# A hybrid attention and conv-FFN block on eight cores: V's scaling and the convolution's halo copies move from GpSimd to VectorE

## The chip, the cores and the metric

The kernel runs on all 8 cores of one Trainium2 chip. Each core computes half of one of the four sequences, as interleaved segments of 512 positions, with no exchange between the cores. The metric is the device time of the slowest core, in microseconds (us). A core has five engines that run their own instruction streams and meet at semaphores: TensorE (PE, matmuls), VectorE (DVE), ScalarE (ACT), GpSimd (POOL) and SyncE (SP, which here issues every DMA).

## The reference, cut to what matters

```
h = RMSNorm(x);  z = h @ W_in                       # u_a, v_a, q, k, v, forget logits
A = spatial_gating(gelu(u_a), gelu(v_a))            # 128-position blocks
c = cumsum(log_sigmoid(f_logit))                    # per head
B = softmax(q k^T / sqrt(64) + c[t] - c[s], s <= t) @ v     # 8 heads of 64
x = x + concat(A, B) @ W_out
a = RMSNorm(x) @ W_up                               # 2 x 2816 columns
a = causal depthwise conv, width 3, + bias
x = x + (silu(g) * val) @ W_down                    # g, val = halves of a
out = RMSNorm(x)
```

Sizes: 4 sequences of 8192 positions, model width 1024, float32 in and out.

## The kernel before, in words

**The front** (to about 980 us) computes the input projection and the gating heads for all 16 segments and stores K, V, Q and part A to memory. A short middle part computes the two positions ahead of each segment, which the convolution needs (the halo). After it the **back half** does the rest for 8 segments, i = 0 to 7, each of 512 queries.

**Attention.** For each segment i and each pair of heads hp it walks over the 8i + 8 key blocks of 128 keys: one *step* a block, 1152 steps in all. Scores come out transposed (keys on partitions), ScalarE takes the exponential into PT (L790), and PE multiplies PT with V (L1418). The forget term is split: exp(c[t] - c[s]) is exp of a difference to a reference position, and the part that depends on the key is multiplied into V. Two references are used, one for queries 0 to 255 of the segment and one for queries 256 to 511, so V is scaled twice: VP[0] and VP[1]. This is done by *chunks* of four key blocks (128 x 520 in bf16), 288 chunks, in `values(n)`: DVE makes VP[0] (L1029) and POOL makes VP[1] (L1188). Each is issued V_AHEAD = 5 steps ahead of the chunk, into one of three buffers, and waits for the weights WG, for V's DMA, and for PE to be done with the chunk three before.

**Linear work.** Between the steps, PE does the rest of the block for the segments, cut into jobs that a planner (`Plan`) lists in one order: transposes (OT, T), output projection (WO), up-projection (UP), down-projection (DN). Its `fin` table gives for each job the step by which it should be done, so the order of instructions on every engine is fixed when the program is built. Jobs use PSUM banks 6 and 7 by turns. A segment has 22 pairs of UP jobs, each pair being the gate half and the value half of 128 of the 2816 columns.

**One UP job** u: PE fills a bank (L1501), ACT copies it to AG[u % 4], columns 2 to 513 (L766), POOL copies the halo, the two positions ahead, into columns 0 and 1 (L1206), and DVE does the three taps of the convolution into Y: L1128 on columns 2 to 513 (it needs no halo), L1132 on columns 1 to 512 and L1135 on 0 to 511. ACT takes the tanh, and DVE forms the gate in two instructions (L1082, L1085), which write ACTT. There are four AG and four Y buffers; ACT's copy into one waits until the gate or tap that read it is done. X receives WO's and DN's results at L1076.

The functions that the change touches, and what calls them:

Of the kernel before, what the change touches and what calls it, by code (L numbers as in the profile page):

```python
# [10 lines left out]
ALU = mybir.AluOpType  # L11
# [146 lines left out]
def build_nc():  # L158
# [16 lines left out]
    fr, st = Front(), Steps()  # L175
    plan = Plan(st, st.last[3] + 5, ("OT", NS - 1, 0, 0))
    NST = st.n
    NPT, NKR, NVR, NPR, NQR = 6, 4, 4, 3, 3
    PV_LAG = 2
    V_AHEAD, WGE_AHEAD, WGD_AHEAD = 5, 8, 11  # L180

    with contextlib.ExitStack() as es:
# [17 lines left out]
        AHALO = T("AHALO", [128, NCH, 2, NT], F32)  # L200
# [70 lines left out]
        VR = [T("VR%d" % i, [128, 4 * VW], BF16) for i in range(NVR)]  # L271
        VP = [[T("VP%d_%d" % (r, i), [128, 4 * VW], BF16) for i in range(NPR)] for r in range(2)]
        QR = [T("QR%d" % i, [128, SEG], BF16) for i in range(NQR)]
        PT = [T("PT%d" % i, [128, 2, SEG], BF16) for i in range(NPT)]
        WG = [T("WG%d" % i, [128, 2, NB, 2], F32) for i in range(2)]
# [34 lines left out]
        s_v = [S("v_in%d" % i) for i in range(NVR)]  # L310
# [491 lines left out]
        def vector_engine(v):  # L802
# [219 lines left out]
            def values(n):  # L1022
                s0, i, hp, kb = st.chunks[n]
                m = 4 * i + hp
                v.wait_ge(s_wg, m + 1)
                v.wait_ge(s_v[n % NVR], 16 * (n // NVR + 1))
                if n >= NPR:
                    v.wait_ge(s_pv, st.chunks[n - NPR][0] + 4)
                v.tensor_tensor(out=VP[0][n % NPR][:, :].rearrange("p (b c) -> p b c", b=8), in0=VR[n % NVR][:, :].rearrange("p (b c) -> p b c", b=8),  # L1029
                                in1=WG[m % 2][:, 0, kb:kb + 4, :].rearrange("p b e -> p (b e)").unsqueeze(2).to_broadcast([128, 8, 65]),  # L1030
                                op=ALU.mult).then_inc(s_vp[0], 1)

            def normalise(m):
                i, hp = m // 4, m % 4
# [52 lines left out]
            def linear(c):  # L1087
# [25 lines left out]
                elif kind == "AT":  # L1113
                    v.wait_ge(s_lf, c + 1)
                    at = bank(b)[:, 0:2 * NT].rearrange("p (a t) -> p a t", a=2)
                    v.tensor_scalar(out=AHALO[:, x, :, :], in0=at, scalar1=FLAG[:, 0:1], scalar2=None, op0=ALU.mult).then_inc(s_ah1, 1)
                    v.wait_ge(s_ah1, x + 1)
                    v.scalar_tensor_tensor(out=AHALO[:, x, :, 2:NT], in0=at[:, :, 0:NT - 2], scalar=FLAG[:, 1:2], in1=AHALO[:, x, :, 2:NT],
                                           op0=ALU.mult, op1=ALU.add).then_inc(e, 1)
                    v.wait_ge(e, c // 2 + 1)  # L1120
                    v.sem_inc(s_ahalo, 1)
                elif kind == "UP":
                    u = 44 * i + 2 * x + y
                    cj = y * NCH + x
                    v.wait_ge(e, c // 2 + 1)
                    if u >= 4:
                        v.wait_ge(s_actt, (u - 4) // 2 + 1)
                    v.tensor_scalar(out=Y[u % 4][:, :], in0=AG[u % 4][:, 2:514], scalar1=WC[:, cj, 2:3], scalar2=BC[:, cj:cj + 1],  # L1128
                                    op0=ALU.mult, op1=ALU.add).then_inc(s_c2, 1)
                    v.wait_ge(s_hal, u + 1)  # L1130
                    v.wait_ge(s_c2, u + 1)
                    v.scalar_tensor_tensor(out=Y[u % 4][:, :], in0=AG[u % 4][:, 1:513], scalar=WC[:, cj, 1:2], in1=Y[u % 4][:, :],  # L1132
                                           op0=ALU.mult, op1=ALU.add).then_inc(s_c1, 1)
                    v.wait_ge(s_c1, u + 1)
                    v.scalar_tensor_tensor(out=Y[u % 4][:, :], in0=AG[u % 4][:, 0:512], scalar=WC[:, cj, 0:1], in1=Y[u % 4][:, :],  # L1135
                                           op0=ALU.mult, op1=ALU.add).then_inc(s_c0, 1)
                    if y == 1 and x:
                        gate(22 * i + x - 1)
                    if i and x < 4 and y == 0:
                        final(i - 1, x)  # L1140
                elif kind == "DN":
                    if i == NS - 1 and x == 0 and y == 0:
                        gate(22 * i + 21)
                    add_x(c, X[i % 2][:, x, y * 512:(y + 1) * 512])
                    if i + 1 < NS and x == 2:
                        if y == 0:
                            norm_rs(i + 1)
                        else:
                            norm_back(i + 1, 0)
                            norm_back(i + 1, 1)  # L1150
                    if i + 1 < NS and x == 3:
                        norm_back(i + 1, 2 + y)
                elif kind == "T":
                    if i and x == 2:
                        final_rs(i - 1)
# [20 lines left out]
        def gpsimd_engine(p):  # L1176
            p.wait_ge(s_constdone, 1)
            p.sem_inc(s_adone, 1)
            p.wait_ge(s_adone, 4)

            def values(n):
                s0, i, hp, kb = st.chunks[n]
                m = 4 * i + hp
                p.wait_ge(s_wg, m + 1)
                p.wait_ge(s_v[n % NVR], 16 * (n // NVR + 1))
                if n >= NPR:
                    p.wait_ge(s_pv, st.chunks[n - NPR][0] + 4)
                p.tensor_tensor(out=VP[1][n % NPR][:, :].rearrange("p (b c) -> p b c", b=8), in0=VR[n % NVR][:, :].rearrange("p (b c) -> p b c", b=8),  # L1188
                                in1=WG[m % 2][:, 1, kb:kb + 4, :].rearrange("p b e -> p (b e)").unsqueeze(2).to_broadcast([128, 8, 65]),
                                op=ALU.mult).then_inc(s_vp[1], 1)  # L1190

            def halo(c):
                kind, i, x, y = plan.kinds[c]
                if kind != "UP":
                    return
                u = 44 * i + 2 * x + y
                if i == 0:
                    p.wait_ge(s_ahalo, x + 1)
                if u >= 4:
                    if y == 0:  # L1200
                        p.wait_ge(s_gt, u // 2 - 1)
                    else:
                        p.wait_ge(s_c0, u - 3)
                if x < 2 and y == 0:
                    p.wait_ge(s_lf, c + 1)
                p.tensor_copy(out=AG[u % 4][:, 0:2], in_=AHALO[:, x, y, 2 * i:2 * i + 2]).then_inc(s_hal, 1)  # L1206

            lin = 0
            for s in range(-V_AHEAD, NST + 1):
                if s + V_AHEAD in st.chunk_at:  # L1210
                    values(st.chunk_at[s + V_AHEAD])
                upto = plan.done_by(s, lin)
                for c in range(lin, upto):
                    halo(c)
                lin = upto
            for c in range(lin, plan.n):
                halo(c)


        def tensor_engine(pe):  # L1220
# [418 lines left out]
```

## Time and profile before

| | us |
|---|---|
| median of three timed runs (3205.63 to 3212.82) | 3206.65 |
| the profiled execution's own time | 3210.66 |
| its span, from first to last instruction, slowest core | 3209.1 |
| spans of the eight cores | 3167.6 to 3209.1 |
| PE busy | 2534.0 (79%) |
| DVE busy | 1946.9 (61%) |
| ACT busy | 1813.7 (57%) |
| POOL busy | 528.7 (16%) |

Busy is the time in which an engine had an instruction running; waiting is not busy. POOL's time is two kinds of instruction only: 288 scalings (382.7 us) and 352 halo copies (155.1 us). All of them lie in the back half. The shares are means over stages that differ, so the rows below are mostly of stretches.

### The profile page before, as it was taken

To read this page: it belongs to the slowest core of one execution; us is meant where nothing else is said; L and a number is where in the kernel's file an instruction comes from. 1 tells how busy PE (TensorE), PEld (TensorE's weight loads), DVE (VectorE), ACT (ScalarE), POOL (GpSimd) and SP (SyncE) were. 2 spreads that over 40 slices of the span, in tenths; PEclk is the share of its full clock that TensorE was granted. 3 is DMA by queue.
4 is the path that set the end of the run, shared out by engine and by line. 5 is a ranking of instruction groups with operands and counts; after the bars stand their busy time and mean duration, and the time that the engine had idled before them with its cause. 6 is when DMAs were issued, how large, how long until landed. Compare 5 with 4: busy or idle time off the path is not lost.

```text
span 3209.1 us, 66440 instructions; the slowest of 8 cores (3167.6 to 3209.1 us)
## 1 busy us (share of the span) xinstructions
PE 2534.0 (79%) x21326; PEld 1136.5 (35%) x21326; DVE 1946.9 (61%) x3452; ACT 1813.7 (57%) x2350; POOL 528.7 (16%) x644
## 2 busy tenths in 40 slices
PE   0666586657837878898898998889989989988866
PEld 0323232323424333333343343334333333433322
DVE  2534554456423677359738936973993796398485
ACT  2333344343205766677776777767777777766221
POOL 0000000000002222223222322322332232222010
PEclk9878787788857899999999999999999999999999
DMA  7363636443173332234325323431532443152230
GB/s 211 112 202 120 188 128 197 160 162 112 47 276 130 102 116 90 79 96 138 108 61 164 108 82 101 145 104 47 169 101 85 115 138 100 50 169 87 64 101 33
DMA packets 233837, 384.93 MB, mean 120 GB/s; under 512 B 18704, under 2 KB 181008, under 8 KB 230304
## 3 DMA queue, kind: packets, MB, share of 16 engines
q1 hardware_dynamic: 233504, 380.69, 37.2%
q8 instruction: 185, 3.03, 0.4%
q14 instruction: 148, 1.21, 0.1%
HBM read 319.15 MB, written 61.47 MB: 119 GB/s over the span
## 4 chain that ended last, share of the span: by engine, by line
PE 38%; DVE 31%; issue 15%; ACT 6%; DMA 5%; SPq 2%; DVEq 2%; ACTq 0%; PEldq 0%
PE PS L1511 9%; DVE Y L1132 7%; DVE Y L1128 7%; PE PS L1418 6%; PE PS L1398 6%; PE PS L1244 4%; PE PS L1459 4%; PE PS L1249 3%; DVE Y L1082 3%; PE PS L1501 3%; DMA WST<-w_up 2%; DVE VP L1029 2%; DVE ACTT L1085 2%; ACT DUMP L571 2%; ACT AG L766 1%
## 5 line engine op out<-in xcount | busy, mean ns | idle before, releaser
L790 ACT ACTIVATE PT<-PS 128x1024 bf16<-128x1024 f32 (+3 forms) x1152 | 1113.1, 995 | 310.5 <-PE PS L1398 256.9
L1501 PE MATMUL PS<-HT,WR 128*128 128x512 bf16 x2816 | 773.4, 394 | 154.7 <-ACT AG L766 106.0
L1188 POOL TENSOR_TENSOR VP<-VR,WG 128x520 bf16<-128x520 bf16 x288 | 382.7, 1329 | 1586.0 <-ACT WG L703 981.9
L1418 PE MATMUL PS<-VP,PT 128*128 128x65 bf16 x8832 | 485.6, 197 | 11.3 <-DVE OB L1047 10.5
L1398 PE MATMUL PS<-QR,KR 64*128 64x512 bf16 (+2 forms) x2304 | 452.6, 389 | 51.6 <-ACT PT L790 49.8
L1418 PEld LDWEIGHTS PS<-VP,PT 128*128 128x128 bf16 x8832 | 352.1, 99 | 257.7 <-issue 255.4
L766 ACT COPY AG<-PS 128x512 f32<-128x512 f32 x352 | 206.9, 594 | 338.7 <-DVE Y L1082 320.5
L1501 PEld LDWEIGHTS PS<-HT,WR 128*128 128x128 bf16 x2816 | 233.9, 100 | 376.8 <-issue 234.6
L1511 PE MATMUL PS<-WD,ACTT 128*128 128x512 bf16 x1408 | 351.3, 378 | 4.8 <-DVE ACTT L1085 4.8
L1206 POOL COPY AG<-AHALO 128x2 f32<-128x2 f32 x352 | 155.1, 456 | 1039.5 <-DVE Y L1082 744.7
L1128 DVE TENSOR_SCALAR Y<-AG,WC,BC 128x512 f32<-128x512 f32 x352 | 284.1, 807 | 54.5 <-ACT AG L766 45.6
L1244 PE MATMUL PS<-WIN,HTA 128*128 128x512 bf16 (+1 forms) x1600 | 288.1, 338 | 33.5 <-ACT VA L642 33.5
L1029 DVE TENSOR_TENSOR VP<-VR,WG 128x520 bf16<-128x520 bf16 x288 | 206.5, 717 | 176.8 <-PE PS L1418 167.0
L1398 PEld LDWEIGHTS PS<-QR,KR 64*128 64x128 bf16 x2304 | 114.1, 93 | 518.2 <-issue 512.6
L1132 DVE SCALAR_TENSOR_TENSOR Y<-AG,WC,Y 128x512 f32<-128x512 f32 x352 | 274.8, 781 | 37.4 <-DVE Y L1128 0.9
L1135 DVE SCALAR_TENSOR_TENSOR Y<-AG,WC,Y 128x512 f32<-128x512 f32 x352 | 271.0, 770 | 37.1 <-DVE Y L1132 0.5
L1076 DVE TENSOR_TENSOR X<-X,PS 128x512 f32<-128x512 f32 (+1 forms) x130 | 89.2, 686 | 298.5 <-PE PS L1511 186.6
L1229 PE MATMUL PS<-ident,HBA 128*128 128x128 bf16 x512 | 47.5, 248 | 265.0 <-DVE HBA L832 250.8
L1249 PE MATMUL PS<-HTA,WIN 128*128 128x512 bf16 x768 | 200.7, 415 | 4.1 <-DVE VSTG L924 2.7
L1244 PEld LDWEIGHTS PS<-WIN,HTA 128*128 128x128 bf16 x1600 | 129.0, 103 | 189.3 <-issue 85.6
L1511 PEld LDWEIGHTS PS<-WD,ACTT 128*128 128x128 bf16 x1408 | 118.2, 97 | 105.9 <-issue 7.4
L1459 PE MATMUL PS<-WR,OUTT 128*128 128x512 bf16 x512 | 141.7, 402 | 17.5 <-ACT OUTT L734 17.0
(155 smaller groups left out, 1949.9 us busy)
## 6 DMA issues: line engine op xcount, KB each, us to landing
WR<-wusc SPq DMA_DIRECT2D x176, 512.0 KB, 3.6
VR<-vsc SPq DMA_DIRECT2D x288, 130.0 KB, 2.5
KR<-ksc SPq DMA_DIRECT2D x288, 128.0 KB, 2.2
XA<-x SPq DMA_DIRECT2D x15, 2048.0 KB, 11.5
WST<-w_up SPq DMA_DIRECT2D x44, 512.0 KB, 7.5
WR<-wosc SPq DMA_DIRECT2D x16, 1024.0 KB, 4.9
X<-x SPq DMA_DIRECT2D x8, 2048.0 KB, 9.0
out<-X SPq DMA_DIRECT2D x32, 512.0 KB, 5.1
```

What stands on the lines that cost most here:

```text
L790: a.activation(out=PT[s % NPT][:, :, d * 128:512], in_=sc[:, :, d * 128:512], func=AF.Exp).then_inc(s_exp, 1)
L1029: v.tensor_tensor(out=VP[0][n % NPR][:, :].rearrange("p (b c) -> p b c", b=8), in0=VR[n % NVR][:, :].rearrange("p (b c) -> p b c", b=8), i ...
L1128: v.tensor_scalar(out=Y[u % 4][:, :], in0=AG[u % 4][:, 2:514], scalar1=WC[:, cj, 2:3], scalar2=BC[:, cj:cj + 1], op0=ALU.mult, op1=ALU.add ...
L1132: v.scalar_tensor_tensor(out=Y[u % 4][:, :], in0=AG[u % 4][:, 1:513], scalar=WC[:, cj, 1:2], in1=Y[u % 4][:, :], op0=ALU.mult, op1=ALU.add ...
L1135: v.scalar_tensor_tensor(out=Y[u % 4][:, :], in0=AG[u % 4][:, 0:512], scalar=WC[:, cj, 0:1], in1=Y[u % 4][:, :], op0=ALU.mult, op1=ALU.add ...
L1188: p.tensor_tensor(out=VP[1][n % NPR][:, :].rearrange("p (b c) -> p b c", b=8), in0=VR[n % NVR][:, :].rearrange("p (b c) -> p b c", b=8), i ...
L1244: i = pe.matmul(b[:, 0:w], lhsT=ht[:, k, t * 128:(t + 1) * 128], rhs=WIN[:, k, c0:c0 + w], start=(k == 0), stop=(k == 7))
L1249: i = pe.matmul(b, lhsT=WIN[:, k, c0:c0 + 128], rhs=ht[:, k, :], start=(k == 0), stop=(k == 7))
L1398: r = pe.matmul(PSUM[:, o + d * 128:o + 512], lhsT=KR[n % NKR][kr, (kb % 4) * 128:(kb % 4 + 1) * 128], rhs=QR[m % NQR][kr, d * 128:512], s ...
L1418: r = pe.matmul(PSUM[:, o:o + 65], lhsT=PT[s % NPT][:, e, q * 128:(q + 1) * 128], rhs=VP[q // 2][n % NPR][:, (kb % 4) * VW + 65 * e:(kb % ...
L1501: r = pe.matmul(b, lhsT=WR[:, q % 4, k * 256 + y * 128:k * 256 + (y + 1) * 128], rhs=HT[:, k, :], start=(k == 0), stop=(k == 7))
L1511: r = pe.matmul(b, lhsT=ACTT[:, k, x * 128:(x + 1) * 128], rhs=WD[:, k, y * 512:(y + 1) * 512], start=(k == 0), stop=(k == NCH - 1))
```

## The change

VectorE makes both VP[0] and VP[1], one right behind the other, and copies the halo ahead of the first tap. POOL has nothing left to do after the front. Semaphores keep their meaning: both VP semaphores and the halo's are now raised by DVE. The halo copy takes over the waits of the first tap.

```
-                v.tensor_tensor(out=VP[0][n % NPR][:, :].rearrange("p (b c) -> p b c", b=8), in0=VR[n % NVR][:, :].rearrange("p (b c) -> p b c", b=8),
-                                in1=WG[m % 2][:, 0, kb:kb + 4, :].rearrange("p b e -> p (b e)").unsqueeze(2).to_broadcast([128, 8, 65]),
-                                op=ALU.mult).then_inc(s_vp[0], 1)
+                for r in range(2):
+                    v.tensor_tensor(out=VP[r][n % NPR][:, :].rearrange("p (b c) -> p b c", b=8), in0=VR[n % NVR][:, :].rearrange("p (b c) -> p b c", b=8),
+                                    in1=WG[m % 2][:, r, kb:kb + 4, :].rearrange("p b e -> p (b e)").unsqueeze(2).to_broadcast([128, 8, 65]),
+                                    op=ALU.mult).then_inc(s_vp[r], 1)
...
-                    v.wait_ge(e, c // 2 + 1)
                     if u >= 4:
                         v.wait_ge(s_actt, (u - 4) // 2 + 1)
+                    v.wait_ge(e, c // 2 + 1)
+                    v.tensor_copy(out=AG[u % 4][:, 0:2], in_=AHALO[:, x, y, 2 * i:2 * i + 2]).then_inc(s_hal, 1)
                     v.tensor_scalar(out=Y[u % 4][:, :], in0=AG[u % 4][:, 2:514], scalar1=WC[:, cj, 2:3], scalar2=BC[:, cj:cj + 1],
...
-            def values(n):
...
-                p.tensor_tensor(out=VP[1][n % NPR][:, :].rearrange("p (b c) -> p b c", b=8), in0=VR[n % NVR][:, :].rearrange("p (b c) -> p b c", b=8),
...
-            def halo(c):
...
-                p.tensor_copy(out=AG[u % 4][:, 0:2], in_=AHALO[:, x, y, 2 * i:2 * i + 2]).then_inc(s_hal, 1)
...
```

DVE in a UP stretch, before: one pair of UP jobs of segment 2, with a scaling between.

```order
L1071 SCALAR_TENSOR_TENSOR X<-X,ST,GF 128x1024
L1029 TENSOR_TENSOR VP_1<-VR,WG 128x520 [waits wg_ready,v_in2,pv]
L1128 TENSOR_SCALAR Y<-AG,WC,BC 128x512 [waits lin_empty0,actt_ready]
L1132 SCALAR_TENSOR_TENSOR Y<-AG,WC,Y 128x512 [waits halo_in,tap2]
L1135 SCALAR_TENSOR_TENSOR Y<-AG,WC,Y 128x512 [waits tap1]
L1082 SCALAR_TENSOR_TENSOR Y<-AG,Y 128x512 [waits tanh_ready,tap0]
L1085 TENSOR_TENSOR ACTT<-Y 128x512 [waits gate]
```

The same place after.

```order
L1072 SCALAR_TENSOR_TENSOR X<-X,ST,GF 128x1024
L1030 TENSOR_TENSOR VP_1<-VR,WG 128x520 [waits wg_ready,v_in2,pv]
L1030 TENSOR_TENSOR VP_1<-VR,WG 128x520
L1129 COPY AG<-AHALO 128x2 [waits actt_ready,lin_empty0]
L1130 TENSOR_SCALAR Y<-AG,WC,BC 128x512
L1134 SCALAR_TENSOR_TENSOR Y<-AG,WC,Y 128x512 [waits halo_in,tap2]
L1137 SCALAR_TENSOR_TENSOR Y<-AG,WC,Y 128x512 [waits tap1]
L1083 SCALAR_TENSOR_TENSOR Y<-AG,Y 128x512 [waits tanh_ready,tap0]
L1086 TENSOR_TENSOR ACTT<-Y 128x512 [waits gate]
```

Two instructions are new: the second scaling, which has no wait, and the halo copy, which carries the tap's waits. The tap behind it has none.

DVE at the end of a down-projection, before (OB is the normalised attention, the second L1061 writes what PE transposes next).

```order
L1042 TENSOR_SCALAR ST<-PS 128x8 [waits pv,ob_ready]
L1044 RECIPROCAL ST<-ST 128x8 [waits den_ready]
L1047 TENSOR_TENSOR OB<-PS,ST 128x2x128 [waits den_ready]
L1047 TENSOR_TENSOR OB<-PS,ST 128x2x128
L1029 TENSOR_TENSOR VP_0<-VR,WG 128x520 [waits wg_ready,v_in2,pv]
L1076 TENSOR_TENSOR X<-X,PS 128x512 [waits lin_full]
L1061 SCALAR_TENSOR_TENSOR Y<-X,ST,G 128x1024 [waits actt_ready]
```

The same place after.

```order
L1043 TENSOR_SCALAR ST<-PS 128x8 [waits pv,ob_ready]
L1045 RECIPROCAL ST<-ST 128x8 [waits den_ready]
L1048 TENSOR_TENSOR OB<-PS,ST 128x2x128 [waits den_ready]
L1048 TENSOR_TENSOR OB<-PS,ST 128x2x128
L1030 TENSOR_TENSOR VP_0<-VR,WG 128x520 [waits wg_ready,v_in2,pv]
L1030 TENSOR_TENSOR VP_0<-VR,WG 128x520
L1077 TENSOR_TENSOR X<-X,PS 128x512 [waits lin_full]
L1062 SCALAR_TENSOR_TENSOR Y<-X,ST,G 128x1024 [waits actt_ready]
```

The second scaling stands ahead of the addition to X. The orders on PE, ACT and SP are unchanged.

## Rows read from the trace of the kernel before

**Rows 1.** The page: engine, busy us, share of span, instructions.

```profile
PE 2534.0 (79%) x21326; PEld 1136.5 (35%) x21326; DVE 1946.9 (61%) x3452; ACT 1813.7 (57%) x2350; POOL 528.7 (16%) x644
```

**Rows 2.** Window, length, busy us of PE, PEld, DVE, ACT, POOL; clock, DMA.

```profile
1414.80:1581.70 166.90, 145.25 (x1294) 61.08 (x1291) 153.74 (x222) 121.64 (x165) 50.45 (x66) 0.98 0.44 138
1303.70:1414.80 111.10, 106.78 (x974) 46.14 (x973) 39.07 (x84) 79.76 (x93) 23.89 (x19) 0.95 0.22 63
1084.50:1303.70 219.20, 170.62 (x1731) 77.99 (x1727) 164.92 (x279) 138.06 (x179) 49.84 (x70) 0.93 0.32 102
3026.00:3160.00 134.00, 93.53 (x363) 36.86 (x361) 119.63 (x178) 35.28 (x66) 16.88 (x42) 0.90 0.28 87
```

**Rows 3.** Who waited for whom, 1415 to 1582: total us, times, longest.

```profile
ACT AG L766 <- DVE Y L1082: 36.8, 20, 4.1
PE PS L1501 <- ACT AG L766: 10.4, 10, 2.8
DVE Y L1128 <- ACT AG L766: 5.4, 1, 5.4
```

**Rows 4.** In order of time, 2001 to 2006: start us, us, engine, line.

```profile
2001.22 0.69 DVE L1085 TENSOR_TENSOR ACTT<-Y 128x512 bf16<-128x512 f32 x1
2001.25 0.82 POOL L1206 COPY AG<-AHALO 128x2 f32<-128x2 f32 x2 [6.70 <-DVE Y L1082]
2001.69 1.95 ACT L790 ACTIVATE PT<-PS 128x1024 bf16<-128x1024 f32 x2
2002.02 1.34 DVE L1128 TENSOR_SCALAR Y<-AG,WC,BC 128x512 f32<-128x512 f32 x1
2002.04 1.05 POOL L1188 TENSOR_TENSOR VP<-VR,WG 128x520 bf16<-128x520 bf16 x1
2003.47 0.75 DVE L1132 SCALAR_TENSOR_TENSOR Y<-AG,WC,Y 128x512 f32<-128x512 f32 x1
2003.51 0.61 ACT L766 COPY AG<-PS 128x512 f32<-128x512 f32 x1
2004.32 0.75 DVE L1135 SCALAR_TENSOR_TENSOR Y<-AG,WC,Y 128x512 f32<-128x512 f32 x1
2004.99 0.69 DVE L1029 TENSOR_TENSOR VP<-VR,WG 128x520 bf16<-128x520 bf16 x1
2005.60 0.54 DVE L1128 TENSOR_SCALAR Y<-AG,WC,BC 128x512 f32<-128x512 f32 x1
```

**Rows 5.** L1128 by window: six UP stretches' sum, then the last stretch.

```profile
sum 995.70, DVE 225.90; mean DVE 37.65
...
3026.00:3160.00 134.00, 23.92 (x44) 0.90 0.28 87
```

**Rows 6.** L1132, then L1135, same six stretches, their sums.

```profile
sum 995.70, DVE 208.03; mean DVE 34.67
...
sum 995.70, DVE 201.62; mean DVE 33.60
```

**Rows 7.** L1029 in the same six stretches: first, last, sum.

```profile
1414.80:1581.70 166.90, 16.20 (x24) 0.98 0.44 138
...
2798.70:2963.00 164.30, 14.54 (x21) 0.98 0.41 131
sum 995.70, DVE 96.02; mean DVE 16.00
```

**Rows 8.** Small instructions of DVE, 35 to 37 us, in order of time.

```profile
35.27 0.71 DVE L858 CAST WMZ<-XA 128x16 bf16<-128x16 f32 x8
36.25 0.17 DVE L825 TENSOR_SCALAR ST<-ST 128x4 f32<-128x4 f32 x1 [0.27 <-DVE WMZ L858]
36.52 0.17 DVE L812 TENSOR_SCALAR ST<-ST 128x4 int32<-128x4 int32 x1
```

**Rows 9.** In order of time, end of a down-projection: DVE, then PE.

```profile
1677.05 0.69 DVE L1029 TENSOR_TENSOR VP<-VR,WG 128x520 bf16<-128x520 bf16 x1
1677.66 0.68 DVE L1076 TENSOR_TENSOR X<-X,PS 128x512 f32<-128x512 f32 x1
...
1678.59 0.22 PE L1468 MATMUL PS<-ident,Y 128*128 128x128 bf16 x1 [1.01 <-DVE X L1076]
```

More of the change, by code:

```diff
@@ L1179, in gpsimd_engine @@
             p.wait_ge(s_adone, 4)
-            def values(n):
[L1182 to L1187, printed above, removed]
-                p.tensor_tensor(out=VP[1][n % NPR][:, :].rearrange("p (b c) -> p b c", b=8), in0=VR[n % NVR][:, :].rearrange("p (b c) -> p b c", b=8),
-                                in1=WG[m % 2][:, 1, kb:kb + 4, :].rearrange("p b e -> p (b e)").unsqueeze(2).to_broadcast([128, 8, 65]),
-                                op=ALU.mult).then_inc(s_vp[1], 1)
-            def halo(c):
[L1193 to L1205, printed above, removed]
-                p.tensor_copy(out=AG[u % 4][:, 0:2], in_=AHALO[:, x, y, 2 * i:2 * i + 2]).then_inc(s_hal, 1)
[L1208 to L1217, printed above, removed]
         def tensor_engine(pe):
```

## The prediction

> **What bounds the kernel now.** I read the page's busy lines first. VectorE (DVE) is busy for 61% of the span and GpSimd (POOL) for 16% [rows 1]; taken alone this says that DVE has room for POOL's work. The average misleads, so the second view is the busy time by stretch [rows 2]. From about 1084 us on, the kernel alternates between up-projection stretches (22 pairs of UP jobs beside attention steps) and the rest (down-projection, output projection, transposes). In the UP stretch 1414.8 to 1581.7 DVE is busy 153.74 of 166.90 us, TensorE (PE) only 145.25; in the stretch between two of them (1303.7 to 1414.8) it is the reverse, PE 106.78 of 111.10 and DVE 39.07. So DVE sets the pace in UP stretches, PE elsewhere.
>
> The third view, who waited for whom in that UP stretch, confirms it [rows 3]: ScalarE's copy into AG waits 36.8 us for DVE's gate, and PE then 10.4 us for that copy to free a bank; DVE's own wait for it is 5.4 us, and that in one piece at the stretch's start. The chain is DVE, then ACT, then PE.
>
> The fourth view is DVE and POOL in order of time in one pair of UP jobs [rows 4]. DVE starts each instruction at, or just before, the end of the last. One row stands out: the tap L1128 takes 1.34 us at 2002.02, and 0.54 us at 2005.60, the same shape both times. Beside the long one POOL runs its scaling of V from 2002.04 for 1.05 us. DVE finishes 0.27 us after POOL. The POOL instruction does not run beside DVE's: it holds it up. So the work that looks free on POOL is partly paid on DVE already.
>
> That is what the Trainium skill says in "SBUF — State Buffer", section "SBUF: two separate sides": VectorE and GpSimd share one port pair by an exclusive lock, whichever starts first holds it for the whole instruction. The trace agrees on this row. By the rule all of this waiting goes when POOL falls silent, which is also what I take below.
>
> **Removed: the stretching.** In the six UP stretches with attention beside them (the 1st, of 1084.5, and the last, without attention, apart) L1128 takes 225.90 us in 6 x 44 = 264 instructions; without POOL's multiply (from 3026 on) 44 take 23.92, or 0.544 each [rows 5]. 225.90 - 264 x 0.544 = 82.3 us of stretch. The other two taps take 208.03 and 201.62 [rows 6] against 0.75 each when alone [rows 4], 264 x 0.75 = 198.0: 10.0 and 3.6 us. DVE's own scaling has 96.02 us in 138 [rows 7] against 0.69: 0.8 us. Sum about 97 us, all of it on the engine that sets the pace, so I count all as regained: -97.
>
> **Added: the second scaling.** It runs right behind the first with no wait of its own. In a row the cost is the distance from start to start, not the duration: the scaling starts at 2004.99 and the next instruction at 2005.60 [rows 4], 0.61 us. The six stretches hold 24, 23, 23, 23, 24 and 21 of them, 138 [rows 7]: 138 x 0.61 = +84. The other 150 lie elsewhere. PE never waits for either scaling in the trace of before, as no such row is among its waits; they are issued five attention steps ahead, several us, and 0.61 more changes nothing there.
>
> **Added: the halo copies.** The trace has no two-element copy on DVE. The nearest is a run of eight copies of 16 elements, 0.71 us in all with the last lasting 0.17: (0.71 - 0.17)/7 = 0.077 us from one start to the next [rows 8]. The tap behind the halo copy waits for nothing new (it starts at column 2 of AG), and the second tap's wait for the halo falls 0.6 us later, when the copy is long done. I take 0.077. The lower end is 0.02, nearly hidden in issue; the upper 0.27, the distance of small instructions each of which waits for the one before [rows 8]. 264 x 0.077 = +20.
>
> The skill's "VectorE: DVE Perf Modes", section on the TRN2 errata, gives 58 cycles plus the elements at 0.96 GHz, 0.06 us for this copy, so by that page the 264 would come to 16 us instead of 20, as an estimate. In the same place it warns that many small instructions pay the fixed cost each time, which speaks against this half of the change. No run here has the copy yet.
>
> Six stretches: -97 + 84 + 20 = +7.5 us.
>
> **The other stretches.** The first UP stretch (1084.5) holds 70 POOL instructions, 44 halos and 26 or 27 scalings, but DVE is busy only 164.92 of 219.20 [rows 2]. At DVE's pace: -16 (the mean of the six) + 26 x 0.61 + 44 x 0.077 = +3.3; as DVE is not the bound throughout, I take half, +1.7. The last UP stretch (3026) has DVE 119.63 busy of 134.00, halos and no scalings, so nothing to regain: 44 x 0.077 = +3.4. In the seven stretches where PE sets the pace there are some 120 scalings; DVE's idle time hides them (72 us idle of 111), with one exception: at each end of a down-projection a scaling stands between the normalising of attention and the last addition to X. At 1677.05 it runs, the addition follows at 1677.66, and PE's next transpose waits 1.01 us for that chain [rows 9]. The second scaling puts 0.61 more there: 7 x 0.61 = +4.3.
>
> **Sum**: +7.5 + 1.7 + 3.4 + 4.3 = +17 us. The profiled execution took 3210.66 (span 3209.1, the rest launch), so 3227.6 for such a one; the median shown, 3206.65, lies 4.0 below it, which gives 3223.6, rounded 3223, or 0.5% slower. Bounds: halo at 0.02 for 308 copies takes 18 us off; halo at 0.27 adds 59.
>
> **Rivals.**
> *Faster: the halo copies hide.* Should a two-element copy cost 0.02, the last scaling of a stage find its slack at the boundaries (0 instead of 4.3), and the first stretch give nothing or a little back, the sum is -97 + 84 + 5 + 1 + 0 = -7, so 3200, and with a scaling that costs 0.59 instead of 0.61 some 3197. The point from which it decides is the copy's price: under 0.03 the exchange of 97 for 84 wins. For it: the copy is eight times smaller than the one measured. Against: 0.077 looks like a fixed cost, not one by elements. Chance 0.12.
> *Slower: ScalarE becomes late.* The regained 0.8 us a pair makes DVE ask for the second copy of a pair sooner. Behind a released copy ScalarE first does two exponentials (1.95 us), then the second copy, which ends at 2004.12 [rows 4]. Unstretched, DVE would come for it 0.65 (0.54 and the gap of 0.11 behind the tap) + 0.85 + 0.67 us after its tap's start at 2002.02, at 2004.19: a margin of 0.07 us. Where no scaling of DVE's lies between, a copy that comes later makes DVE wait, which it hardly does now. If half of the 97 is lost this way: 3223 + 48 = 3271; if a quarter, 3247. For it: ScalarE waits in order behind PE. Against: it is itself waiting 36.8 us for DVE in a stretch, so it has slack to be early. Chance 0.17, centre 3247.
> *Slower: a dependent copy.* If the halo copy is fully exposed, 0.27 each, 308 x 0.19 = +59, 3282. Against: nothing right behind it needs it. Chance 0.05.
> *The stretch isn't caused by POOL.* Then nothing is regained and the sum is 97 higher, 3320: L1128 would stay at 0.82 on average. The one row of 3026 at 0.544 and the pairing in rows 4 speak against it; chance 0.03.
>
> **How the numbers follow.** My forecast has 0.63, with 3208 to 3238 as its own range (halo between 0.04 and 0.11, boundary between 0 and 8 us). Within 0.2% (about what a measurement of this kernel can tell from no change) means 3200.2 to 3213.1: a fifth of my forecast's chance lies there (0.13) and half of the first rival's (0.06): 0.19. Faster by more: the other half of that rival, and 0.05 out of my forecast's chance for what I don't see: 0.11. Slower: 0.70. The range of 3201 to 3250 leaves out about a tenth at each end.
>
> **What would show it.** In the profile after: L1130 (the first tap) at 0.54 us on average and the other taps at 0.75, none over 1 us. Two scalings 0.61 apart. The halo copy with its start 0.06 to 0.08 ahead of the tap. A UP stretch within 2 us of 166 and DVE's share in it still above 90%. DVE's busy total up by about 200 for the scalings and down by about 115 for the stretch. If DVE shows idle time ahead of L1130 for ScalarE's copy, the second rival is at work. If UP stretches are under 163 us, the copy is cheaper than I took it; if over 175, it or the ScalarE rival costs more. PE waiting for a scaling would prove the hidden-elsewhere step wrong.

## The result and the profile after

The changed kernel takes 3218.41 us (median of 13 executions) against 3208.62 for the kernel before (13). The ratio is 1.0031, 95% interval 1.0018 to 1.0045: **about 10 us slower**, between 6 and 14. The forecast was 17 us slower, with 3223 as the time and 3201 to 3250 as the range. Some executions of every kernel here ran longer, with the cores of one die at a lower granted clock; all ratios and stretch sums leave them out, so that experiments 2, 3 and 8 have one execution each and no ratio, and the row marked * below is of four cores.

The page after, its busy line, answers to [rows 1]:

```profile
span 3214.3 us, 64807 instructions; the slowest of 8 cores (3187.7 to 3214.3 us)
...
PE 2490.3 (77%) x20962; PEld 1132.9 (35%) x21326; DVE 2013.2 (63%) x4092; ACT 1812.9 (56%) x2350; POOL 0.2 (0%) x4
```

GpSimd's 528 us of busy time are gone and VectorE has only 66 more. Both are poor guides: while GpSimd's multiply held one of VectorE's instructions up, that instruction counted as busy, and most of VectorE's new work takes the place of such time.

The costliest instructions of VectorE after, whole span (columns: busy us, mean ns, idle time ahead and what ended it):

```profile
L1030 DVE TENSOR_TENSOR VP<-VR,WG 128x520 bf16<-128x520 bf16 x576 | 376.0, 695 | 167.0 <-PE PS L1382 155.5 <-DVE AHALO L1119 6.0 <-DMA VR<-vsc 3.8
L1134 DVE SCALAR_TENSOR_TENSOR Y<-AG,WC,Y 128x512 f32<-128x512 f32 x352 | 264.6, 752 | 38.4 <-DVE Y L1130 2.3
L1137 DVE SCALAR_TENSOR_TENSOR Y<-AG,WC,Y 128x512 f32<-128x512 f32 x352 | 264.4, 751 | 37.1 <-DVE Y L1134 0.5
L1130 DVE TENSOR_SCALAR Y<-AG,WC,BC 128x512 f32<-128x512 f32 x352 | 190.7, 542 | 0.0
...
L1129 DVE COPY AG<-AHALO 128x2 f32<-128x2 f32 x352 | 57.8, 164 | 51.6 <-ACT AG L766 38.2 <-DVE ACTT L1086 12.2 <-DVE AHALO L1119 1.0
```

The first tap (L1130, before L1128) is at 542 ns on average and the other two at 752 and 751: the stretch of [rows 5, 6] is gone. The wait for ScalarE's copy, 38.2 us, is now ahead of the halo copy, as that took over the wait. New in the view is an idle time of 12.2 us, in 69 pieces, that the gate's second instruction (L1086) ends.

One pair of UP jobs after, in order of time, VectorE, the counterpart of [rows 4]:

```profile
2002.27 0.68 DVE L1083 SCALAR_TENSOR_TENSOR Y<-AG,Y 128x512 f32<-128x512 f32 x1
2003.06 0.69 DVE L1086 TENSOR_TENSOR ACTT<-Y 128x512 bf16<-128x512 f32 x1
2003.93 0.17 DVE L1129 COPY AG<-AHALO 128x2 f32<-128x2 f32 x1 [0.17 <-DVE ACTT L1086]
2004.00 0.54 DVE L1130 TENSOR_SCALAR Y<-AG,WC,BC 128x512 f32<-128x512 f32 x1
2004.65 0.75 DVE L1134 SCALAR_TENSOR_TENSOR Y<-AG,WC,Y 128x512 f32<-128x512 f32 x1
2005.51 0.75 DVE L1137 SCALAR_TENSOR_TENSOR Y<-AG,WC,Y 128x512 f32<-128x512 f32 x1
2006.17 1.30 DVE L1030 TENSOR_TENSOR VP<-VR,WG 128x520 bf16<-128x520 bf16 x2
2007.39 0.16 DVE L1129 COPY AG<-AHALO 128x2 f32<-128x2 f32 x1
2007.46 0.54 DVE L1130 TENSOR_SCALAR Y<-AG,WC,BC 128x512 f32<-128x512 f32 x1
```

The tap follows its halo copy by 0.07 us, both times. The two scalings take 1.22 from start to next start, 0.61 each. But behind the gate the copy starts at 2003.93, 0.87 after L1086, where the tap alone started 0.80 after it before (2001.22 to 2002.02 in [rows 4]). Of each of the 69 idle pieces of 0.17 us in the view above 0.07 is new, 4.8 us in all, and I had not counted it.

**Where the time went, by stretch.** Each profiled core was cut at the first taps: a UP stretch runs from its first tap to its last, the rest from there to the next. Medians over the cores of one profile each, us, with the experiments below:

| kernel | first UP stretch | UP stretches 1 to 6 | last UP stretch | rest between (7) |
|---|---|---|---|---|
| before | 212.6 | 972.7 | 130.3 | 753.6 |
| changed | 213.2 | 977.3 | 135.0 | 758.5 |
| both scalings on VectorE, halos on GpSimd | 210.7 | 956.5 | 130.7 | 761.3 |
| halos on VectorE, scalings as before | 219.2 | 993.3 | 134.6 | 756.3 |
| changed, halos in the gaps | 211.1 | 967.6 | 131.8 | 758.5 |
| no second scaling | 209.8 | 886.3 | 130.3 | 757.7 |
| GpSimd's scaling twice | 223.2 | 1059.2 | 130.3 | 752.3 |
| halos in gaps, second scaling late * | 210.0 | 961.6 | 131.8 | 757.6 |
| changed, waits in the old order | 213.6 | 975.5 | 133.7 | 759.3 |
| halos in gaps, old order of waits | 212.1 | 964.7 | 130.4 | 759.2 |
| both scalings on VectorE, second late | 210.4 | 951.9 | 130.0 | 755.0 |

From before to changed: +0.6, +4.6, +4.7, +4.9 = +14.8 us in these parts, by one profile each; the timed difference is 10 with an interval of 6 to 14. How far each column can be trusted is seen from the spread over cores. The last UP stretch agrees within 0.1 us. The sum of stretches 1 to 6 has 972.6 to 973.2 before and 976.8 to 978.4 after, so a difference of one us in it can't be read. The first has 212.0 to 215.4 before and 212.4 to 213.6 after, so its +0.6 says nothing. The time up to the first tap (1046 to 1085 us from core to core) and stretches in which TensorE's granted clock was lower blur the sum.

In UP stretches 1 to 6 every instruction of VectorE can be charged with the time from its start to the next start (one core before, one after): scalings 84.5 to 167.2 (+82.7), first tap 250.0 to 167.4 (-82.6), second 230.8 to 221.3 (-9.6), third 176.4 to 173.0 (-3.4), the weights' small instructions and the final norm -4.5, halo copies +18.3, the gate's second instruction +3.2, all else +0.5. Charged this way the parts must add up to the measured +4.6, idle time included; the list says where the time went, not what caused it.

### The profile page after: what moved, and what is told of

Same layout as the page of the kernel before. It is cut to its first block, busy times and chain, and to the rows that moved or that the text cites. A ratio compares the mean times of both kernels' runs of the same rounds, so it can differ in the third digit from the quotient of the medians.

```text
span 3214.3 us, 64807 instructions; the slowest of 8 cores (3187.7 to 3214.3 us)
## 1 busy us (share of the span) xinstructions
PE 2490.3 (77%) x20962; PEld 1132.9 (35%) x21326; DVE 2013.2 (63%) x4092; ACT 1812.9 (56%) x2350; POOL 0.2 (0%) x4
## 4 chain that ended last, share of the span: by engine, by line
PE 40%; DVE 27%; issue 16%; ACT 7%; DMA 6%; SPq 2%; DVEq 1%; ACTq 0%; PEldq 0%
PE PS L1475 9%; PE PS L1362 6%; PE PS L1382 6%; DVE Y L1134 6%; PE PS L1465 4%; PE PS L1208 4%; DVE VP L1030 4%; PE PS L1423 4%; DVE Y L1130 4%; PE PS L1213 3%; DVE Y L1083 3%; ACT PT L790 3%; DMA WST<-w_up 2%; ACT DUMP L571 2%; DMA WST<-w_in 1%
## 5 line engine op out<-in xcount | busy, mean ns | idle before, releaser
L1465 PE MATMUL PS<-HT,WR 128*128 128x512 bf16 x2633 | 730.3, 393 | 174.5 <-ACT AG L766 116.0
L1030 DVE TENSOR_TENSOR VP<-VR,WG 128x520 bf16<-128x520 bf16 x576 | 376.0, 695 | 167.0 <-PE PS L1382 155.5
L1475 PE MATMUL PS<-WD,ACTT 128*128 128x512 bf16 x1330 | 337.5, 380 | 9.6 <-DVE ACTT L1086 3.1
L1208 PE MATMUL PS<-WIN,HTA 128*128 128x512 bf16 (+1 forms) x1568 | 277.1, 331 | 42.0 <-ACT VA L642 40.6
L1134 DVE SCALAR_TENSOR_TENSOR Y<-AG,WC,Y 128x512 f32<-128x512 f32 x352 | 264.6, 752 | 38.4 <-DVE Y L1130 2.3
L1137 DVE SCALAR_TENSOR_TENSOR Y<-AG,WC,Y 128x512 f32<-128x512 f32 x352 | 264.4, 751 | 37.1 <-DVE Y L1134 0.5
L1130 DVE TENSOR_SCALAR Y<-AG,WC,BC 128x512 f32<-128x512 f32 x352 | 190.7, 542 | 0.0
L1423 PE MATMUL PS<-WR,OUTT 128*128 128x512 bf16 x475 | 134.1, 404 | 15.5 <-ACT OUTT L734 13.4
L1193 PEld LDWEIGHTS PS<-ident,HBA 128*128 128x128 bf16 x512 | 39.0, 112 | 291.8 <-issue 287.7
L588 ACT CAST WBF<-WST 128x2048 bf16<-128x2048 f32 x37 | 70.4, 1902 | 116.5 <-DMA WST<-w_up 70.7
```

The lines of the kernel that those rows point to most:

```text
L1030: v.tensor_tensor(out=VP[r][n % NPR][:, :].rearrange("p (b c) -> p b c", b=8), in0=VR[n % NVR][:, :].rearrange("p (b c) -> p b c", b=8), i ...
L1208: i = pe.matmul(b[:, 0:w], lhsT=ht[:, k, t * 128:(t + 1) * 128], rhs=WIN[:, k, c0:c0 + w], start=(k == 0), stop=(k == 7))
L1423: r = pe.matmul(b, lhsT=OUTT[:, k, y * 128:(y + 1) * 128], rhs=w[:, k, :], start=(k == 0), stop=(k == 7))
L1465: r = pe.matmul(b, lhsT=WR[:, q % 4, k * 256 + y * 128:k * 256 + (y + 1) * 128], rhs=HT[:, k, :], start=(k == 0), stop=(k == 7))
L1475: r = pe.matmul(b, lhsT=ACTT[:, k, x * 128:(x + 1) * 128], rhs=WD[:, k, y * 512:(y + 1) * 512], start=(k == 0), stop=(k == NCH - 1))
```

## Experiments

**1. The scalings alone.** Both scalings on VectorE, the halo copies stay where they were.

```
-                v.tensor_tensor(out=VP[0][n % NPR]...
+                for r in range(2):
+                    v.tensor_tensor(out=VP[r][n % NPR]...
...
-            def values(n):        # GpSimd's, with its call
```

> Half of the change: both scalings on VectorE, the halo copies stay on GpSimd. Additive theory: the profile after shows the scalings' exchange at 82.7 - 100.1 = -17.4 us in the six UP stretches (1 to 6), about 0 in the last, about -5 in the first, and +5 in the rest (boundaries), so the whole is 10 to 17 us faster than before (ratio 0.995 to 0.997) and about 27 faster than the changed kernel; first tap at 0.54 us. Rival, that GpSimd's halo copies hold VectorE too once it runs closer behind them, or that ScalarE is late: ratio 1.000 or above, with taps over 0.6 us on average or idle time of VectorE ahead of L1128.

Measured: 3191.15 us median, ratio **0.995** (0.993 to 0.9969), 16 us faster than before. UP stretches 1 to 6: 956.5 against 972.7, -16.2, the exchange of -100.1 for +82.7 (-17.4) to about a us. The first stretch gave 1.9 us instead of 5, and the rest between took 7.7 more instead of 5. VectorE in these stretches and between (1403 to 2943 us):

```profile
L1030 DVE TENSOR_TENSOR VP<-VR,WG 128x520 bf16<-128x520 bf16 x450 | 293.8, 694 | 128.9 <-PE PS L1406 127.7 <-DVE ST L817 0.9 <-issue 0.3
L1133 DVE SCALAR_TENSOR_TENSOR Y<-AG,WC,Y 128x512 f32<-128x512 f32 x264 | 198.4, 752 | 28.2 <-DVE Y L1129 0.9
L1136 DVE SCALAR_TENSOR_TENSOR Y<-AG,WC,Y 128x512 f32<-128x512 f32 x264 | 198.4, 751 | 27.9 <-DVE Y L1133 0.5
L1129 DVE TENSOR_SCALAR Y<-AG,WC,BC 128x512 f32<-128x512 f32 x264 | 143.3, 543 | 23.6 <-ACT AG L766 18.3
```

All taps run at their undisturbed length although GpSimd still makes 352 halo copies. So the multiply stretches the taps, not the copies, and this half of the change is a gain. The rival falls.

**2. The halo copies alone.** The edit swaps the two waits ahead of them, as the whole change does.

```
-                    v.wait_ge(e, c // 2 + 1)
                     if u >= 4:
                         v.wait_ge(s_actt, (u - 4) // 2 + 1)
+                    v.wait_ge(e, c // 2 + 1)
+                    v.tensor_copy(out=AG[u % 4][:, 0:2], in_=AHALO[:, x, y, 2 * i:2 * i + 2]).then_inc(s_hal, 1)
...
-            def halo(c):          # GpSimd's, with its loop
```

> The other half: halo copies on VectorE, the second scaling stays on GpSimd. Additive theory: the exchange of scalings is as before, 0; the copies add 18.3 + 3.7 us in UP stretches 1 to 6, 4.6 in the last, 3.5 in the first: 27 to 32 us slower than before (ratio 1.009), stretch of the first tap as before (mean 0.8 us). If the halves are not additive (a halo copy can itself be held by GpSimd's multiply, or can take the stretch on itself) the ratio lies off 1.009 by more than 0.003.

Measured: 3238.71 us in one execution, 32 above the median before. UP stretches 1 to 6: 993.3, +20.6; the last +4.3; the first +6.6. With experiment 1: -16.2 + 20.6 = +4.4 in stretches 1 to 6, where the whole change gave +4.6. The halves add. One expectation missed, that the first tap stays long: it is at its base, and others are long in its place.

```profile
L1136 DVE SCALAR_TENSOR_TENSOR Y<-AG,WC,Y 128x512 f32<-128x512 f32 x264 | 227.9, 863 | 29.3 <-DVE Y L1133 2.3
L1133 DVE SCALAR_TENSOR_TENSOR Y<-AG,WC,Y 128x512 f32<-128x512 f32 x264 | 217.4, 824 | 28.5 <-DVE Y L1129 1.4
...
L1129 DVE TENSOR_SCALAR Y<-AG,WC,BC 128x512 f32<-128x512 f32 x264 | 143.4, 543 | 0.0
L1085 DVE TENSOR_TENSOR ACTT<-Y 128x512 bf16<-128x512 f32 x131 | 107.1, 818 | 13.7
```

GpSimd's multiply no longer starts behind its halo copies, at the same moment as the first tap, but anywhere; what it holds now are the instructions with two inputs in SBUF, the second and third tap and the gate.

**3. The suspected cost taken away.** The kernel before without GpSimd's scaling and the waits for it. TensorE reads VP[0] for both halves, so the output is not the reference's.

```
-                p.tensor_tensor(out=VP[1][n % NPR]...      # GpSimd's values(n), with its call
...
-                    pe.wait_ge(s_vp[1], n + 1)
...
-                                      rhs=VP[q // 2][n % NPR]...
+                                      rhs=VP[0][n % NPR]...
```

> Takes the suspected cost away: the kernel before with GpSimd's scaling left out; TensorE reads the first scaled V for both halves (the output is not the reference's), so the second reference's weights are not applied. GpSimd still copies halos. Theory (GpSimd's multiply holds VectorE for about 100 us in UP stretches 1 to 6 and some 10 in the first): 100 to 120 us faster than before, ratio 0.963 to 0.969, first tap 0.54 us. Rival (the long taps come from something else, as DMA or ScalarE): ratio 1.000 and the taps stay at 0.8 us.

Measured: 3112.66 us in one execution, 94 below the median before, where 100 to 120 was expected. The taps are at their base, in all six stretches:

```profile
L1130 DVE SCALAR_TENSOR_TENSOR Y<-AG,WC,Y 128x512 f32<-128x512 f32 x264 | 198.4, 751 | 27.5
L1133 DVE SCALAR_TENSOR_TENSOR Y<-AG,WC,Y 128x512 f32<-128x512 f32 x264 | 198.3, 751 | 27.6
...
L1126 DVE TENSOR_SCALAR Y<-AG,WC,BC 128x512 f32<-128x512 f32 x264 | 143.1, 542 | 33.7 <-ACT AG L765 27.8 <-DVE ACTT L1083 0.5
```

UP stretches 1 to 6 lose 86.4 us of the 100 that the stretching had cost. VectorE's wait for ScalarE's copy is 27.8 us where it was 18.7 in the same stretches before, which is 9 us of the 14 that did not come. The long taps come from GpSimd's multiply. With it the kernel takes 94 us more, for work that looked hidden.

**4. The suspected cost doubled.** GpSimd scales twice, first into a scratch tile.

```
+                p.tensor_tensor(out=SCR[n % 2]..., in0=VR[n % NVR]..., in1=WG[m % 2][:, 1, kb:kb + 4, :]..., op=ALU.mult).then_inc(s_scr, 1)
                 p.tensor_tensor(out=VP[1][n % NPR]...
```

> Doubles the suspected cost: GpSimd makes its scaling twice, first into a scratch tile, then into VP[1]; else the kernel before. Theory (while GpSimd multiplies, a VectorE instruction that starts is held until it ends): slower, by about as much again as the 100 us of stretch if the second multiply catches an instruction of VectorE too (ratio 1.025 to 1.04), and the mean of the first tap goes from 0.81 toward 1.0 us or that of the others rises from 0.78. Rival (GpSimd's work costs VectorE nothing): ratio 1.000.

Measured: 3298.86 us, ratio **1.0284** (1.0245 to 1.0323), 91 us slower; UP stretches 1 to 6 +86.5. Without, once and twice the multiply: 886, 973, 1059 us. Each costs the same 86. Between the first and the last of the six stretches the first tap is at 904 ns on average (856 before) and the second at 1016 (788). In order of time:

```profile
2015.60 0.69 DVE L1031 TENSOR_TENSOR VP<-VR,WG 128x520 bf16<-128x520 bf16 x1
2015.69 1.52 POOL L1192 TENSOR_TENSOR SCR<-VR,WG 128x520 bf16<-128x520 bf16 x1
2016.21 1.28 DVE L1130 TENSOR_SCALAR Y<-AG,WC,BC 128x512 f32<-128x512 f32 x1
2017.17 1.23 POOL L1195 TENSOR_TENSOR VP<-VR,WG 128x520 bf16<-128x520 bf16 x1
2017.59 1.35 DVE L1134 SCALAR_TENSOR_TENSOR Y<-AG,WC,Y 128x512 f32<-128x512 f32 x1
```

The engines go by turns: the tap ends at 2017.49, 0.28 after the first multiply's end at 2017.21, and the next tap, started at 2017.59, ends at 2018.94, 0.54 after the second multiply's end (2018.40). The first multiply is long as well, 1.52 us: VectorE's own scaling (2015.60) was running when it started.

**5. The halo copies in VectorE's gaps.** As the changed kernel, but each copy stands where VectorE waits for its own last result.

```
+                    if y == 0 and x >= 2:
+                        v.wait_ge(s_gt, u // 2 - 1)
+                        halo(u, 0)
                     if u >= 4:
                         v.wait_ge(s_actt, (u - 4) // 2 + 1)
                     v.wait_ge(e, c // 2 + 1)
-                    v.tensor_copy(out=AG[u % 4][:, 0:2], ...
+                    if y == 0 and x < 2:
+                        halo(u, 0)
                     v.tensor_scalar(out=Y[u % 4][:, :], in0=AG[u % 4][:, 2:514], ...
+                    if y == 0:
+                        if u >= 4:
+                            v.wait_ge(s_c0, u - 2)
+                        halo(u + 1, 1)
```

> As the changed kernel, but the halo copies stand where VectorE waits for its own last result: that of the gate half ahead of the wait for the gate's second instruction, that of the value half between the first two taps of the gate half. Theory (a copy costs 0.07 us of issue and, for the gate half, another 0.07 behind a wait, and both fit into gaps that are there anyway): 22 us less in UP stretches 1 to 6, 4.6 less in the last, 3.5 in the first, so some 25 to 30 us faster than the changed kernel, and 10 to 17 faster than before (ratio 0.995 to 0.997). Rival (the copy lengthens whatever it stands beside, gap or not): as the changed kernel, 1.003.

Measured: ratio 0.9988 (0.9968 to 1.0008), 14 us below the changed kernel, about half of what was expected, and by this interval not to be told from the kernel before. Stretches 1 to 6 gave 9.7 us instead of 22, the last 3.2 instead of 4.6. The copies of the value half are free: 2001.24 after a tap at 2000.78, the second tap at 2001.43, 0.65 as without a copy:

```profile
1999.91 0.69 DVE L1086 TENSOR_TENSOR ACTT<-Y 128x512 bf16<-128x512 f32 x1
2000.52 0.16 DVE L1127 COPY AG<-AHALO 128x2 f32<-128x2 f32 x1
2000.78 0.55 DVE L1137 TENSOR_SCALAR Y<-AG,WC,BC 128x512 f32<-128x512 f32 x1
2001.24 0.16 DVE L1127 COPY AG<-AHALO 128x2 f32<-128x2 f32 x1
2001.43 0.75 DVE L1145 SCALAR_TENSOR_TENSOR Y<-AG,WC,Y 128x512 f32<-128x512 f32 x1
```

Those of the gate half are not: the tap still starts 0.87 after L1086. That pointed to the waits, not the copy. (Where a scaling lies between gate and tap there is no gap, and the copy costs its 0.07: at 2030.99 behind a scaling, with the tap at 2031.06.)

**6. The order of two waits.** The change had also swapped them: the wait for ScalarE's copy, long fulfilled, now stood behind the one for the gate, which blocks.

```
+                    v.wait_ge(e, c // 2 + 1)
                     if u >= 4:
                         v.wait_ge(s_actt, (u - 4) // 2 + 1)
-                    v.wait_ge(e, c // 2 + 1)
```

> The changed kernel with its two waits ahead of the halo copy put back in the order of before: first for ScalarE's copy, then for the gate. In the changed kernel VectorE starts 0.87 us after the gate's second instruction where it started 0.80 after it before. Theory A (the wait that stands second costs 0.07 of its own once the first has been waited out): 0.80 again, 3.7 us less in UP stretches 1 to 6, 1.3 less in the last, 5 to 6 in all; ratio to before 1.001 to 1.002, against 1.003 for the changed kernel. Theory B (the 0.07 belongs to the copy, as an instruction with a wait of its own): 0.87 as in the changed kernel, the sums of the UP stretches unchanged.

Measured: ratio 1.0017 (0.9996 to 1.0039), 3215.6 us. The time alone cannot tell it from the changed kernel; the profile can. The last UP stretch, where all eight cores agree within 0.1 us, goes from 135.0 to 133.7, the 1.3 of theory A, and the copy starts at 0.79 or 0.80 again:

```profile
3046.24 0.69 DVE L1086 TENSOR_TENSOR ACTT<-Y 128x512 bf16<-128x512 f32 x1
3047.04 0.17 DVE L1129 COPY AG<-AHALO 128x2 f32<-128x2 f32 x1
3047.12 0.54 DVE L1130 TENSOR_SCALAR Y<-AG,WC,BC 128x512 f32<-128x512 f32 x1
```

Stretches 1 to 6 gave 1.8 us of the 3.7, by medians; the cores lie between 974.0 and 975.6, so between half and nearly all of it.

**7. Both: copies in the gaps, waits in the old order.**

```
+                    v.wait_ge(e, c // 2 + 1)
                     if u >= 4:
                         v.wait_ge(s_actt, (u - 4) // 2 + 1)
-                    v.wait_ge(e, c // 2 + 1)
                     if y == 0 and x < 2:
                         halo(u, 0)
```

> The kernel with halo copies in VectorE's gaps, with the order of the two waits put back as well. In that kernel the value half's copy already costs nothing (0.46 + 0.19 = 0.65 us from the first tap to the second, as without it), while the gate half's tap starts at 0.87 behind the gate. Theory A: 0.80, so the copy is free in that gap too; UP stretches 1 to 6 some 4 to 5 us shorter than in that kernel (967.6), about 963. Theory B (the copy's own semaphore or issue delays what waits behind it): 0.87, and 967 to 968.

Measured: ratio **0.9978** (0.9968 to 0.9989), 7 us faster than before, with GpSimd idle. The last UP stretch is 130.4 us, that of before without any halo copy on VectorE (130.3): there both kinds of copy are free.

```profile
3044.40 0.69 DVE L1086 TENSOR_TENSOR ACTT<-Y 128x512 bf16<-128x512 f32 x1
3045.01 0.16 DVE L1127 COPY AG<-AHALO 128x2 f32<-128x2 f32 x1
3045.20 0.55 DVE L1137 TENSOR_SCALAR Y<-AG,WC,BC 128x512 f32<-128x512 f32 x1
```

In stretches 1 to 6, 964.7: less than the 4 to 5 expected came (2.9). That is still 8 us above experiment 1 (956.5), which leaves the copies on GpSimd.

**8. The boundary.** To test the term at the end of a down-projection, the second scaling was issued behind the linear jobs of its step, first on top of the kernel of experiment 5.

```
                 if s + V_AHEAD in st.chunk_at:
-                    values(st.chunk_at[s + V_AHEAD])
+                    values(st.chunk_at[s + V_AHEAD], [0])
...
                     linear(lin)
                     lin += 1
+                if s + V_AHEAD in st.chunk_at:
+                    values(st.chunk_at[s + V_AHEAD], [1])
```

> As the kernel with the halo copies in the gaps, and the second scaling issued behind the linear jobs of its step instead of ahead of them. At the end of a down-projection the addition to X then no longer waits for it. Theory: the 0.6 us at each of seven boundaries come back, with the lower granted clock that a longer stall of TensorE there can bring: 4 to 8 us faster than the kernel with halos in gaps, 14 to 24 faster than before (ratio 0.9925 to 0.9955). Rival (what the boundary regains is lost elsewhere, because the scaling now falls behind a tap whose wait it blocks): no difference to that kernel, or slower.

Measured: 3190.96 us in one execution, 16 below the median before, inside the expected 14 to 24, but one execution decides nothing. By the profile the gain lies elsewhere than expected: on the same four cores the rest between the stretches was 757.6 against 758.4, no clear gain, and UP stretches 1 to 6 were 961.6 against 967.2, where none had been expected.

**9. The same move on experiment 1's kernel.**

> Both scalings on VectorE, halo copies on GpSimd as in the faster half of the change, and the second scaling issued behind the linear jobs of its step. In the kernel with halos in the gaps this move took 6 us off UP stretches 1 to 6 (967.6 to 961.6). Theory (the move spreads VectorE's work so that ScalarE and TensorE wait less): again about 6 us, UP stretches 1 to 6 at about 950 against 956.5, ratio to before 0.992 to 0.994. Rival (those 6 us came from the run's die at the lower clock or from the gaps): 956 to 957, ratio 0.995.

Measured: 3185.94 us, ratio **0.9935** (0.9922 to 0.9948): 21 us faster than before, the fastest kernel here. Stretches 1 to 6 lost 4.6 us (956.5 to 951.9) of the 6 expected, and the rest 6.3 (761.3 to 755.0), of which 2.8 in the stretch of the one boundary that waits. At the boundary that [rows 9] show, TensorE's wait was 1.01 us before, then, in the changed kernel:

```profile
1668.52 1.30 DVE L1030 TENSOR_TENSOR VP<-VR,WG 128x520 bf16<-128x520 bf16 x2
1669.73 0.68 DVE L1077 TENSOR_TENSOR X<-X,PS 128x512 f32<-128x512 f32 x1
...
1670.67 0.22 PE L1432 MATMUL PS<-ident,Y 128*128 128x128 bf16 x1 [1.63 <-DVE X L1077]
```

and with the second scaling late:

```profile
1668.34 0.69 DVE L1030 TENSOR_TENSOR VP<-VR,WG 128x520 bf16<-128x520 bf16 x1
1668.95 0.68 DVE L1077 TENSOR_TENSOR X<-X,PS 128x512 f32<-128x512 f32 x1
...
1669.88 0.22 PE L1458 MATMUL PS<-ident,Y 128*128 128x128 bf16 x1 [1.02 <-DVE X L1077]
```

The wait is as before again.

## Why the prediction held, and where it did not

The time, the sign and the range held: 3218 against 3223, and 10 us slower where 17 was the forecast. Part of that is luck, as one of the terms came from a step that failed. By its own steps:

- **What bounds.** Right. Of the 100 us of stretching on VectorE, 86 came off the UP stretches when the multiply was left out, 86 came on when it was doubled, and 264 small copies added 20.6.
- **Removed: the stretching, -97.** Right, measured -100.1 (with some 4 us on small instructions that I left out). That GpSimd's multiply is the cause is shown by taking it away (-86) and doubling it (+86). The prediction says that the row at 2002 agrees with the lock of the Trainium skill, "SBUF — State Buffer", section "SBUF: two separate sides". It does in that the two do not run together, but the tap stands there 0.02 us ahead of the multiply and is the one that is held, so these start times don't show that the first to start keeps the other out.
- **Added: the second scaling, +84.** Right, 82.7.
- **Added: the halo copies, +20.** Right in the term named: 18.3 in these stretches, 0.07 each, not 0.077 and far from 0.27. Missing was the 0.07 behind each gate that no scaling follows (+3.2 there, +1.3 in the last stretch), from the swapped waits. I had read in the order that the copy "takes over the waits" and not that their order had changed. Experiment 6 shows it in the last stretch to the tenth of a us.
- **Six stretches, +7.5.** +4.6. The misses of -3 and +3 above cancel, and the scaling and the copies came out 1.3 and 2 us lower than priced.
- **First stretch, +1.7**: +0.6, less than the cores of one kernel differ there, so the halving is not tested. **Last, +3.4**: +4.7, of which 3.1 is the copies and 1.3 the waits.
- **The boundaries, 7 x 0.61 = +4.3.** This step failed; that the rest between stretches grew by 4.9 is luck. TensorE's waits for the addition to X, from 1300 to 3030 us, before and after:

```profile
PE PS L1468 <- DVE X L1076: 4.2, 4, 2.0
```

```profile
PE PS L1432 <- DVE X L1077: 4.8, 4, 2.0
```

  Only one boundary waits longer, by the 0.62 I had priced; I had multiplied one boundary by seven without looking at the other six. At the longest wait, 1.98 us at 2235.4, no scaling stands ahead of the addition, and at others the scaling is done microseconds before it (started at 2506.49, the addition at 2511.27).

  Of the 4.9 us, 3.7 lie in the rest stretch with that one boundary (111.8 to 115.5 us). The lines are that stretch on two cores of the changed kernel, then on two of the kernel before (cut at whole tenths of a us; columns: length, busy us of PE, PEld, DVE, ACT, POOL, granted clock, DMA):

```profile
1568.00:1683.50 115.50, 107.14 (x957) 47.29 (x976) 50.59 (x106) 82.55 (x96) 0.00 (x0) 0.94 0.22 67
1543.40:1656.50 113.10, 106.07 (x975) 45.93 (x976) 50.51 (x106) 82.36 (x96) 0.00 (x0) 0.97 0.22 68
```

```profile
1577.90:1690.30 112.40, 106.26 (x974) 46.00 (x975) 41.09 (x86) 81.89 (x96) 23.77 (x18) 0.97 0.22 68
1563.70:1674.90 111.20, 103.44 (x957) 45.77 (x976) 41.13 (x87) 82.04 (x96) 23.78 (x18) 0.98 0.23 70
```

  All eight cores of the changed kernel have the wait of 1.62 or 1.63 us. Six of them take 115.5 or 115.6 us at a granted clock of 0.94, the other two 113.1 or 113.2 at 0.97. Before, all wait 1.01 or 1.02; four take 112.5 at 0.97 and four 111.2 at 0.98. At the same clock of 0.97 the change is thus 0.6 or 0.7 us, the wait itself. The rest goes with the clock, and part of the lower clock comes ahead of the wait, at the stretch's start, core 2 of the changed kernel:

```profile
1568.00:1576.00 8.00, 5.75 (x30) 2.01 (x31) 4.78 (x9) 4.19 (x5) 0.00 (x0) 0.57 0.27 97
```

  So the longer wait cannot be the whole cause of the lower clock. Over the kernels there is still a pattern: the five with both scalings ahead of the addition take 114.8 to 115.9 us here (the changed kernel, experiments 1, 5, 6 and 7), the six others 111.8 to 113.6. The second scaling at this place costs about 2.4 us by the means of the two groups, 0.6 of it as a wait. By what way the rest comes stays open, as does the growth elsewhere: experiment 3, with no second scaling at all, has +4.1 us in the rest, of which 0.6 lie here.
- **Rivals.** ScalarE late: not seen; VectorE's wait for its copy is 38.2 us after and was 45.6 before. The halo at 0.02, or at 0.27: neither. The stretch not from GpSimd: refuted.

VectorE's busy total rose by 66 us where I had said 85 (200 for the scalings, 115 back). Scalings in a row overlap by 0.08 us, and busy time counts that once, so they added about 170. The copies added 25, which that sum had left out. The taps and small instructions gave back about 125.

## What to carry to other kernels

GpSimd's work beside a VectorE that sets the pace is not free: look at how long VectorE's instructions take while GpSimd has one running, and price a move by that stretch (here 0.7 us regained for each 0.61 added). Take the parts of such a change apart: the large instruction was worth moving (0.995), the small ones were not (352 copies of two elements at 0.07 to 0.14 us on the critical engine), unless they stand in a gap that the engine leaves between dependent instructions. And put a wait that is long fulfilled ahead of one that blocks, not behind it (1.3 us in the last stretch here, too little to be seen in the whole time). Last, a stall priced at one boundary holds for that one: look at the others before multiplying.

## What the runs showed of the hardware

- A tap of VectorE's that starts well inside GpSimd's multiply ends only after it. The first tap, with one input in SBUF, goes from 0.54 us to 1.2 to 1.4 and ends 0.28 after the multiply. The second and third, with two inputs in SBUF, go from 0.75 to 1.35 to 1.6 (most of those held in experiments 2 and 4) and end 0.55 after it. Not all instructions are held: in the kernel before 25 additions to X and 34 normalisings, with one of their inputs in PSUM, start beside a running multiply and take 0.69 and 0.42 us as always.
- It goes the other way too. A scaling of VectorE's that starts up to 0.1 us before the multiply takes its 0.69 us, and the multiply, 1.05 us at its shortest, then takes 1.5 to 1.6.
- GpSimd's two-element copies hold nothing that can be seen: in experiment 1, 74 first taps and 157 scalings start beside one and take 0.55 and 0.69 us. The copies themselves take 0.5 us on average.
- The Trainium skill, "SBUF — State Buffer", section "SBUF: two separate sides", names a lock for the whole instruction, which VectorE's instructions take in a two-port mode, and with two SBUF inputs against a GpSimd one that reads SBUF. The trace agrees for two inputs. The first tap is held as well, but no run shows in which mode it runs.
- In this kernel the cost is the same for each multiply: 0, 1 and 2 of them a chunk give 886, 973 and 1059 us.
- A two-element copy on VectorE lasts 0.164 us and delays an independent successor by 0.07; in a gap between dependent instructions, nothing.
- A fulfilled wait behind a blocking one costs 0.07 us (0.87 against 0.80 with the two the other way round).
